# Two-stack transformer kernel: first output tiles after a norm multiplied side by side over k, with four weight units split during the norm

## The chip, the cores and the metric

One core of a Trainium2 chip runs the whole program in one launch. The metric is the device time in microseconds of one execution, as the median of several. Matrix products run on TensorE (PE in the profile, with its weight loads as PEld), elementwise work on VectorE (DVE) and ScalarE (ACT), a few elementwise steps and transfers on GpSimd (POOL), and SyncE (SP) issues nearly all transfers from HBM.

## The reference

Two stacks of two layers work on 256 latent tokens and 256 context tokens of width 1024. All arithmetic is fp32.

```
first_block, layer i:   hl = modulate(x, ml[0], ml[1])            # and hc for the context
                        yl, yc = mlstm_mixer (i=0) or mla_mixer (i=1)
                        x = layer_norm(ALPHA*x + ml[2]*yl)
                        f = conv_ffn(modulate(x, ml[3], ml[4]))   # (silu(conv3(h@w_gate)) * (h@w_up)) @ w_out
                        x = layer_norm(ALPHA*x + ml[5]*f)
second_block, layer l:  z = modulate(rms_norm(x, g1)) @ w_in
                        x = x + mod[2] * token_mixers(z) @ w_out
                        x = x + mod[5] * (relu(modulate(rms_norm(x, g2)) @ w1)**2 @ w2)
return rms_norm(x, final_g)
```

What matters here: eight times a norm and its modulation (or, at the start, the modulation alone) is followed by a product of the modulated activations with a large weight matrix. All 1024 features of a token go into its norm, so no product can start before the norm's sums are complete.

## The kernel before

**Layout.** Activations lie with features on the 128 partitions and tokens on the free axis: a full activation is 8 k-tiles of 128x512, and the latent half alone 8 k-tiles of 128x256. An fp32 product is made of three reduced-precision products: every operand is split into a high part (a rounding copy on ACT, `h_hi`, `w_hi`) and a low part (a subtraction on DVE, `h_lo`, `w_lo`), and PE adds hi·hi, lo·hi and hi·lo in the same PSUM bank.

**Weights.** They arrive in 456 units of up to 128x1024, in the fixed order in which PE uses them. A ring of four (`RING = 4`) holds `raw`, `w_hi` and `w_lo`. ACT makes `w_hi` of unit u (line 883) once the DMA has landed and PE is done with unit u-4; DVE makes `w_lo` (line 1358) and posts `w_split`. `split_to(n)` in both engines' programs splits all units below n; `phase` calls it two units ahead (`LEAD = 2`), so that when a phase ends, two units of the next are split.

**A phase** (`Linear` and the function `linear` on PE) goes over groups of output columns. A group of 256 columns is two output tiles of 128 rows and has two units, one with k = 0 to 3 and one with k = 4 to 7. For each unit PE takes tile m = 0 and then m = 1, with three products for each k. Four PSUM banks are used in turn, tile t in bank t mod 4; a bank is free again when DVE or ACT has read it (`free_dve`, `free_act`).

```
for g in range(len(ph.groups)):
    for c, ks in enumerate(ph.chunks):
        pe.wait_ge(sem("w_split"), u + 1)
        for m in range(ph.tpg):
            for kk, k in enumerate(ks):
                if each and g == 0 and m == 0:
                    pe.wait_ge(sem(each[0]), each[1] + k + 1)
```

With `each`, the first tile of a phase waits for `h_lo` of each k-tile as it comes.

**The phases behind a norm** are `up` (start of the kernel), `f0in0`, `dkv` with `dkr`, `f1in0`, `kv0`, `g0in0`, `kv1` and `g1in0`. `f1in0` and `g1in0` work on the latent half (products of 256 columns), the others on all 512. `f0in0`, `f1in0`, `g0in0` and `g1in0` have 8 or 11 groups; `kv0` and `kv1` have two; `dkv` has one (two tiles) and `dkr` one tile.

**The norms.** In `layer_norm` DVE subtracts the mean from eight tiles (line 1702), ACT squares them (line 900), PE sums the squares over partitions (line 536), ACT takes the logarithm and the exponential of the sum (`root`, lines 910 and 912, with a load of a function table ahead of each), then DVE, ACT and POOL scale and modulate tile by tile, ACT makes `h_hi` and DVE `h_lo` (line 1694). In `rms` the squares are made behind the tiles of the phase before (`squares_behind`) and added up by DVE (line 1668), PE sums them in one product (line 554), `root` follows, and then DVE (1845), ACT (1220) and DVE (1837) make `h_lo`. For `kv0` the squares are made by ACT and summed by PE just ahead of `rms`.

**Behind the first tiles.** In `f0in0` and `f1in0` (`conv_ffn`) DVE runs a three-tap convolution on the even tile (lines 1480 to 1488), which frees its bank; ACT then applies silu (1102) and splits two further units; DVE makes their `w_lo` and multiplies with the odd tile (1746), which frees that bank. In `g0in0` and `g1in0` (`mlp`) ACT applies relu (1123), copies a high part (1117) and splits. In `kv0` and `kv1` ACT copies the tiles (1143) and splits.

**Modulation vectors** are sums of products on DVE (line 1374), one or two instructions of 128x1024 behind the split of a unit. The table `ADA_PACE` says how many of these "macs" go with how many units of a phase; there are 176, taken in a fixed order.

Of the kernel before, what the change touches and what calls it, by code (L numbers as in the profile page):

```python
# [27 lines left out]
P = 128  # L28
# [10 lines left out]
RING = 4  # L39
# [10 lines left out]
ADA_PACE = {"og": (1, 1), "up": (0, 1), "v": (1, 1), "qk": (1, 1), "mo": (1, 1), "f1": (0, 1), "z0": (0, 1), "z1": (0, 1),  # L50
            "g0out0": (1, 1)}

# [7 lines left out]
def rng(full):  # L60
    return slice(0, T) if full else LAT
# [27 lines left out]
def plan():  # L89
# [62 lines left out]
    for u, (ph, g, c, _, _) in enumerate(units):  # L152
        count, every = ADA_PACE.get(ph.name, ADA_PACE.get(ph.name[:2], (1, 2)))
        if u < RING or (u - ph.u0) % every or (todo and todo[0] >= 2 * ADA_LAYER and u < mout + 6):
            continue
        for _ in range(min(count, len(todo))):
            macs.append((u, todo.pop(0)))
# [71 lines left out]
def two_stacks(nc, A):  # L229

    with ExitStack() as ctx:
# [122 lines left out]
        def w_slot(u):  # L354
            return u % RING
# [107 lines left out]
        def _(pe):  # L463
# [20 lines left out]
            def linear(name, hi, lo, ready=(), each=None, behind=None, between=None):  # L484
# [5 lines left out]
                r = rng(ph.full)  # L490
                for g in range(len(ph.groups)):
                    for c, ks in enumerate(ph.chunks):
                        u = ph.u0 + g * ph.nch + c
                        s = w_slot(u)
                        pe.wait_ge(sem("w_split"), u + 1)
                        for m in range(ph.tpg):
                            t = ph.t0 + g * ph.tpg + m
                            if c == 0 and t >= BANKS:
                                freed, n = TILES[t - BANKS]
                                pe.wait_ge(sem(f"free_{freed}"), n)  # L500
# [16 lines left out]
                            if c == ph.nch - 1:  # L517
                                mm.then_inc(sem("tile_done"), 1)
                            elif m == ph.tpg - 1:
                                mm.then_inc(sem("unit_used"), 1)  # L520
                        if between:
                            between(g, c)
                    if behind:
                        behind(g)

            def sum_squares(n, bank, cols, lhs, width):
# [36 lines left out]
            hid = lambda full: (lambda k: hid_hi[:, k, rng(full)], lambda k: hid_lo[:, k, rng(full)])  # L563
            linear("up", *h0, each=("h_lo", 0))
            linear("v", *mx, each=("up_lo", 0))
# [195 lines left out]
            for l in range(2):  # L761
                full = l == 0
                if l == 0:
                    sum_squares(8, 5, slice(0, T), ones[:], T)
                linear(f"kv{l}", *hx(True), each=("h_lo", 8 * (4 + 2 * l)))
                r, n = rng(full), (T if full else CTX)
# [105 lines left out]
        def _(act):  # L872
# [202 lines left out]

            def layer_norm(n, full, col, n_h):

                ln_squares(full, n)
                r = rng(full)
# [53 lines left out]

            layer_norm(0, True, 0, 1)
            conv_ffn("f0", True)
            layer_norm(1, True, 8, 2)


# [59 lines left out]
            only_split("aout")  # L1198
            layer_norm(2, False, 16, 3)
            conv_ffn("f1", False)  # L1200
# [11 lines left out]

            def rms(n_h, full, chunk, par):
# [11 lines left out]
            for l in range(2):  # L1225
                full = l == 0
                r, n = rng(full), (T if full else CTX)
                if l == 0:
                    act.wait_ge(sem("ctx2_in"), 16)
                    act.wait_ge(sem("xb"), 32)  # L1230
                    for t in range(8):
                        square(X[:, t, :], T)
                rms(4 + 2 * l, True, 0, l)
                phase(f"kv{l}", copy_to(lambda i: z[:, 6 + i, :]))
# [106 lines left out]
                squares_behind(f"wo{l}", full)  # L1341
                rms(5 + 2 * l, full, 3, l)
                mlp(f"g{l}", full)
# [3 lines left out]
        def _(dve):  # L1347
# [348 lines left out]

            def layer_norm(n, full, gcol_at, n_h):
# [52 lines left out]

            layer_norm(0, True, 0, 1)
            conv_ffn("f0", 0, True)
            modulation(1, 0, 16)
            modulation(1, 16, 48, 1)
            layer_norm(1, True, 8, 2)
            dve.tensor_scalar(X[:, :, LAT], X[:, :, LAT], ALPHA, None, ALU.mult).then_inc(sem("dve_chain"), 1)
# [65 lines left out]
            residual("aout", False, 1, 2, "tiles")  # L1822
            layer_norm(2, False, 16, 3)
            conv_ffn("f1", 1, False)
# [4 lines left out]

            def rms(n_h, full, par, chunk):  # L1830
                r = rng(full)
                rstd(n_h > 4)

# [42 lines left out]
            for l in range(2):  # L1876
# [7 lines left out]
                rms(4 + 2 * l, True, l, 0)  # L1884
                only_split(f"kv{l}")
# [165 lines left out]
                residual(f"wo{l}", full, l, 2, "squares")  # L2051
                rms(5 + 2 * l, full, l, 3)
                mlp(f"g{l}", full, l)
# [100 lines left out]
```

## Time and profile before

| | us |
|---|---|
| median of 3 runs | 2668.16 (2667.55 to 2668.57) |
| the profiled execution, its own time | 2672.38 |
| its span, first to last instruction | 2670.7 |
| PE busy | 2468.2 (92%) |
| DVE busy | 1603.8 (60%) |
| ACT busy | 1014.4 (38%) |
| mean granted TensorE clock | 0.953 |

PE is busy nearly throughout, the two elementwise engines are not. The granted clock is the share of full speed that PE's clock had; it has the two levels 1.0 (2.4 GHz) and 0.5 (1.2 GHz).

### The profile page before, as it was taken

How to read it: one execution, taken by the hardware profiler on the slowest of the kernel's cores; microseconds unless marked ns; L12 is line 12 of the kernel's file. 1: busy time of each engine (PE TensorE's matmuls, PEld its weight loads, DVE VectorE, ACT ScalarE, POOL GpSimd, SP SyncE). 2: the span in 40 equal slices, each digit the busy share in tenths (PEclk: the TensorE clock that was granted, in tenths of full speed). 3: DMA queues.
4: the chain of work that ended last, by engine and by line, in shares of the span. 5: the costliest groups of instructions: out<-in, count | busy, mean ns of one | idle time of the engine just before them, and what ended most of it. 6: DMA issues, size and time to landing. Idle time of an engine off the chain costs nothing. (4 is left out here: it accounts for less than half of the span.)

```text
span 2670.7 us, 30903 instructions
## 1 busy us (share of the span) xinstructions
PE 2468.2 (92%) x12224; PEld 1975.2 (74%) x12224; DVE 1603.8 (60%) x2603; ACT 1014.4 (38%) x1525; POOL 64.3 (2%) x104
## 2 busy tenths in 40 slices
PE   7999999999998999988989988977899999877997
PEld 4878777766766888866569986655688888766997
DVE  6775755435567757756567663764655443574654
ACT  2322312345424222226345444444332232454543
POOL 0000000100001000002000000000000000000000
PEclk9999999999999999999889999978999999978999
DMA  8355444613343343434225552200235332221553
GB/s 316 100 206 189 159 157 174 236 63 126 129 147 112 139 144 142 142 111 137 71 87 186 187 168 71 79 24 24 104 140 206 135 133 95 91 79 64 174 178 123
DMA packets 95802, 357.15 MB, mean 134 GB/s; under 512 B 10969, under 2 KB 11353, under 8 KB 93353
## 3 DMA queue, kind: packets, MB, share of 16 engines
q1 hardware_dynamic: 93082, 339.37, 36.4%
q0 software_dynamic: 2576, 15.82, 1.6%
q8 instruction: 96, 1.57, 0.2%
q14 instruction: 48, 0.39, 0.0%
HBM read 349.90 MB, written 5.24 MB: 133 GB/s over the span
## 5 line engine op out<-in xcount | busy, mean ns | idle before, releaser
L1358 DVE TENSOR_TENSOR w_lo<-raw,w_hi 128x1024 fp32r<-128x1024 f32 (+1 forms) x456 | 542.9, 1208 | 360.1 <-ACT w_hi L883 359.7
L515 PE MATMUL PS<-h_hi,w_hi 128*128 128x512 f32 (+1 forms) x1904 | 668.8, 351 | 65.3 <-DVE h_lo L1694 22.8
L883 ACT ACTIVATE w_hi<-raw 128x1024 fp32r<-128x1024 f32 (+1 forms) x456 | 461.0, 1041 | 545.2 <-PE PS L515 537.9
L515 PE MATMUL PS<-h_lo,w_hi 128*128 128x512 f32 (+1 forms) x1904 | 661.4, 347 | 0.0
L515 PE MATMUL PS<-h_hi,w_lo 128*128 128x512 f32 (+1 forms) x1904 | 661.0, 347 | 0.0
L515 PEld LDWEIGHTS PS<-h_hi,w_hi 128*128 128x128 f32 x1904 | 365.9, 192 | 131.2 <-issue 56.6
L515 PEld LDWEIGHTS PS<-h_hi,w_lo 128*128 128x128 f32 x1904 | 366.2, 192 | 47.5
L515 PEld LDWEIGHTS PS<-h_lo,w_hi 128*128 128x128 f32 x1904 | 367.0, 193 | 45.2 <-issue 0.5
L515 PE MATMUL PS<-hid_hi,w_hi 128*128 128x512 f32 (+1 forms) x864 | 292.3, 338 | 0.0
L515 PE MATMUL PS<-hid_hi,w_lo 128*128 128x512 f32 (+1 forms) x864 | 292.2, 338 | 0.0
L515 PE MATMUL PS<-hid_lo,w_hi 128*128 128x512 f32 (+1 forms) x864 | 292.2, 338 | 0.0
L1374 DVE SCALAR_TENSOR_TENSOR ada_ring<-ada_ring,crow 128x1024 f32<-128x1024 f32 x176 | 214.6, 1219 | 6.6 <-DMA ada_ring<-in_ada 6.6
L515 PEld LDWEIGHTS PS<-hid_hi,w_hi 128*128 128x128 f32 x864 | 162.6, 188 | 19.8 <-DVE hid_lo L1725 0.2
L515 PEld LDWEIGHTS PS<-hid_lo,w_hi 128*128 128x128 f32 x864 | 162.6, 188 | 19.7
L515 PEld LDWEIGHTS PS<-hid_hi,w_lo 128*128 128x128 f32 x864 | 162.6, 188 | 19.6
L1676 DVE SCALAR_TENSOR_TENSOR xv<-PS,mod,xv 128x256 f32<-128x256 f32 x144 | 65.2, 480 | 186.2 <-PE PS L515 185.8
L515 PE MATMUL PS<-m_lo,w_hi 128*128 128x512 f32 x384 | 152.3, 397 | 0.0
L1374 DVE SCALAR_TENSOR_TENSOR ada_junk<-ada_ring,crow 128x1024 f32<-128x1024 f32 x112 | 136.2, 1216 | 0.0
L515 PE MATMUL PS<-m_hi,w_hi 128*128 128x512 f32 x256 | 103.3, 404 | 7.6 <-DVE w_lo L1358 5.3
L515 PE MATMUL PS<-m_hi,w_lo 128*128 128x512 f32 x256 | 102.3, 400 | 0.0
L515 PE MATMUL PS<-w_hi,m_hi 128*128 128x512 f32 x256 | 101.3, 396 | 1.0 <-DVE wgt L1488 1.0
L515 PE MATMUL PS<-w_lo,m_hi 128*128 128x512 f32 x256 | 101.3, 396 | 0.0
(314 smaller groups left out, 2886.6 us busy)
## 6 DMA issues: line engine op xcount, KB each, us to landing
raw<-in_weights SPq DMA_DIRECT2D x434, 512.0 KB, 4.6
ada_ring<-in_ada SPq DMA_DIRECT2D x176, 512.0 KB, 3.7
raw<-in_weights SPq DMA_DIRECT2D x22, 384.0 KB, 4.1
qk<-in_ada SPq DMA_DIRECT2D x4, 1024.0 KB, 11.1
xv<-in_ada SPq DMA_DIRECT2D x4, 1024.0 KB, 13.1
m_hi<-h_spill POOLq DMA_DIRECT2D x4, 1024.0 KB, 8.3
wgt<-in_x SPq DMA_DIRECT2D x2, 1024.0 KB, 22.6
h_spill<-h_hi POOLq DMA_DIRECT2D x1, 2048.0 KB, 10.0
```

The lines of the kernel that those rows point to most:

```text
L515: mm = pe.matmul(out, a, b, start=(k == 0 and i == 0), stop=(k == ph.k_tiles - 1 and i == 2))
L883: act.activation(w_hi[:, s, 0:w], raw[:, s, 0:w], ACT.Copy).then_inc(sem("w_hi"), 1)
L1358: dve.tensor_tensor(w_lo[:, s, 0:w], raw[:, s, 0:w], w_hi[:, s, 0:w].bitcast(F32), ALU.subtract)\
L1374: dve.scalar_tensor_tensor(out=ada_junk[:] if v < nv - 1 else w, in0=w, scalar=1.0, in1=crow[:, v, :], op0=ALU.mult, op1=ALU.mult, accum_o ...
L1676: ins = dve.scalar_tensor_tensor(out=X[:, i, c], in0=PS[:, t % BANKS, c], scalar=scalar(par, chunk, i, v), in1=X[:, i, c], op0=ALU.mult, o ...
```

## The change

On PE a new function `front` takes over the first one or two groups of each of the eight phases (up to four tiles, one per PSUM bank). It goes over k outside and over the tiles inside for k = 0 to 5 (`OUTER = 6`), and then finishes tile by tile with k = 6 and 7. `dkv` and `dkr` form one front of three tiles; `up` has one group in it. On ACT and DVE four units instead of two are split before the activations of the norm are made: on ACT ahead of the squares in `layer_norm` and ahead of `root` in `rms`, on DVE behind the subtractions of the mean and ahead of the wait for `root`. Macs no longer go with the first four units of such a phase: they leave `f0in0` (11 to 9), `dkv` and `dkr` (2 to 0), `kv0` (2 to 0) and `g0in0` (8 to 6), and go into `f0out0` (6 to 12) and `g0out1` (1 to 3).

```diff
-            "g0out0": (1, 1)}
+            "g0out0": (1, 1), "f0out0": (1, 1)}
+FRONT = {"up": 1, "f0in0": 2, "dkv": 1, "dkr": 1, "f1in0": 2, "kv0": 2, "g0in0": 2, "kv1": 2, "g1in0": 2}
+OUTER = 6
...
-        if u < RING or (u - ph.u0) % every or (...):
+        if u < RING or ph.name in FRONT and u < ph.u0 + RING or (u - ph.u0) % every or (...):
...
-                for g in range(len(ph.groups)):
+                for g in range(FRONT.get(name, 0), len(ph.groups)):
...
+            def front(names, hi, lo, each):
+                r = rng(LIN[names[0]].full)
+                parts = [(LIN[name], g, m) for name in names for g in range(FRONT[name]) for m in range(LIN[name].tpg)]
+                def products(ph, g, m, k):
+                    t, c = ph.t0 + g * ph.tpg + m, k // ph.kc
+                    u = ph.u0 + g * ph.nch + c
+                    if m == 0 and k % ph.kc == 0:
+                        pe.wait_ge(sem("w_split"), u + 1)
+                    if k == 0 and t >= BANKS:
+                        freed, n = TILES[t - BANKS]
+                        pe.wait_ge(sem(f"free_{freed}"), n)
+                    at = k % ph.kc * ph.width + m * P
+                    w = (w_hi[:, w_slot(u), at:at + P], w_lo[:, w_slot(u), at:at + P])
+                    for i, (a, b) in enumerate(((w[0], hi(k)), (w[0], lo(k)), (w[1], hi(k)))):
+                        mm = pe.matmul(PS[:, t % BANKS, r], a, b, start=(k == 0 and i == 0), stop=(k == 7 and i == 2))
+                    if k == 7:
+                        mm.then_inc(sem("tile_done"), 1)
+                    elif m == ph.tpg - 1 and k % ph.kc == ph.kc - 1:
+                        mm.then_inc(sem("unit_used"), 1)
+                for k in range(OUTER):
+                    pe.wait_ge(sem(each[0]), each[1] + k + 1)
+                    for ph, g, m in parts:
+                        products(ph, g, m, k)
+                for ph, g, m in parts:
+                    for k in range(OUTER, 8):
+                        if (ph, g, m) == parts[0]:
+                            pe.wait_ge(sem(each[0]), each[1] + k + 1)
+                        products(ph, g, m, k)
...
-                linear(f"{tag}in0", *hx(full), each=("h_lo", 8 * n_h))
+                front((f"{tag}in0",), *hx(full), ("h_lo", 8 * n_h))
+                linear(f"{tag}in0", *hx(full))
...
-            linear("dkv", *hx(True), each=("h_lo", 16))
-            linear("dkr", *hx(True))
+            front(("dkv", "dkr"), *hx(True), ("h_lo", 16))
... (ACT, layer_norm)
+                if following:
+                    split_to(LIN[following].u0 + RING)
                 ln_squares(full, n)
... (ACT, rms)
+                split_to(LIN[following].u0 + RING)
                 root(RSTD[:, r], 5, r, D, RMS_SUMS.get(n_h))
... (DVE, layer_norm, behind the subtractions of the mean)
+                if following:
+                    split_to(LIN[following].u0 + RING)
                 rstd()
... (DVE, rms)
+                split_to(LIN[following].u0 + RING)
                 rstd(n_h > 4)
```

**PE, start of `g0in0`.** Before, with what each row waits for (names: `PS` is PSUM, the two operands behind the arrow):

```order
L515 MATMUL PS<-h_hi,w_hi 128x512 [waits h_lo,free_dve,w_split]
L515 MATMUL PS<-h_lo,w_hi 128x512
L515 MATMUL PS<-h_hi,w_lo 128x512
L515 MATMUL PS<-h_hi,w_hi 128x512 [waits h_lo]
L515 MATMUL PS<-h_lo,w_hi 128x512
L515 MATMUL PS<-h_hi,w_lo 128x512
L515 MATMUL PS<-h_hi,w_hi 128x512 [waits h_lo]
```

Now, at the same place:

```order
L547 MATMUL PS<-h_hi,w_hi 128x512 [waits free_dve,w_split,h_lo]
L547 MATMUL PS<-h_lo,w_hi 128x512
L547 MATMUL PS<-h_hi,w_lo 128x512
L547 MATMUL PS<-h_hi,w_hi 128x512 [waits free_dve]
L547 MATMUL PS<-h_lo,w_hi 128x512
L547 MATMUL PS<-h_hi,w_lo 128x512
L547 MATMUL PS<-h_hi,w_hi 128x512 [waits free_dve,w_split]
L547 MATMUL PS<-h_lo,w_hi 128x512
L547 MATMUL PS<-h_hi,w_lo 128x512
L547 MATMUL PS<-h_hi,w_hi 128x512 [waits free_dve]
L547 MATMUL PS<-h_lo,w_hi 128x512
L547 MATMUL PS<-h_hi,w_lo 128x512
```

Three products stood between two waits for `h_lo` before; now there are twelve, into four banks, and the third unit of the phase is used right away.

**ACT, norm ahead of `g0in0`.** Before, from the last squares on:

```order
L900 ACTIVATE xv<-xv 128x512 x4
L910 ACT_TABLE_LOAD
L910 ACTIVATE xv<-PS,eps 128x512
L912 ACT_TABLE_LOAD
L912 ACTIVATE xv<-xv 128x512
L1220 ACTIVATE h_hi<-xv,mod 128x256 x16
L883 ACTIVATE w_hi<-raw 128x1024 x2
L1123 ACTIVATE xv<-PS 128x512 x2
L1117 ACTIVATE hid_hi<-xv 128x512
L883 ACTIVATE w_hi<-raw 128x1024 x2
```

Now:

```order
L938 ACTIVATE xv<-xv 128x512 x4
L921 ACTIVATE w_hi<-raw 128x1024 x2
L948 ACT_TABLE_LOAD
L948 ACTIVATE xv<-PS,eps 128x512
L950 ACT_TABLE_LOAD
L950 ACTIVATE xv<-xv 128x512
L1261 ACTIVATE h_hi<-xv,mod 128x256 x16
L1163 ACTIVATE xv<-PS 128x512 x2
L1157 ACTIVATE hid_hi<-xv 128x512
L921 ACTIVATE w_hi<-raw 128x1024 x2
```

The two copies of the third and fourth unit stood behind `h_hi` and now stand between the last square and the table load of the logarithm. The same holds ahead of `kv0`, `kv1` and `g1in0`. The fifth and sixth unit stay behind the first two evacuated tiles.

**DVE, start of `f0in0`.** Before, from the end of the norm on:

```order
L1717 TENSOR_SCALAR xv<-xv 128x4096
L1358 TENSOR_TENSOR w_lo<-raw,w_hi 128x1024
L1374 SCALAR_TENSOR_TENSOR ada_junk,mod_dot<-ada_ring,crow 128x1024
L1374 SCALAR_TENSOR_TENSOR ada_ring,mod_dot<-ada_ring,crow 128x1024
L1358 TENSOR_TENSOR w_lo<-raw,w_hi 128x1024
L1480 TENSOR_SCALAR xv<-PS,vec1 128x512
L1485 SCALAR_TENSOR_TENSOR xv<-PS,vec1,xv 128x2x255
L1488 SCALAR_TENSOR_TENSOR xv<-PS,vec1,xv 128x2x255
L1358 TENSOR_TENSOR w_lo<-raw,w_hi 128x1024
```

Now:

```order
L1760 TENSOR_SCALAR xv<-xv 128x4096
L1521 TENSOR_SCALAR xv<-PS,vec1 128x512
L1526 SCALAR_TENSOR_TENSOR xv<-PS,vec1,xv 128x2x255
L1529 SCALAR_TENSOR_TENSOR xv<-PS,vec1,xv 128x2x255
L1399 TENSOR_TENSOR w_lo<-raw,w_hi 128x1024
L1415 SCALAR_TENSOR_TENSOR ada_junk,mod_dot<-ada_ring,crow 128x1024
L1415 SCALAR_TENSOR_TENSOR ada_ring,mod_dot<-ada_ring,crow 128x1024
L1399 TENSOR_TENSOR w_lo<-raw,w_hi 128x1024
L1789 TENSOR_TENSOR xv<-xv,PS 128x512
```

Two subtractions and a mac are gone from the place between the norm and the first convolution; the fifth unit's subtraction still stands behind that convolution.

## Rows read from the trace of the kernel before

**Rows 1.** Waits of PE, whole kernel: total, times, longest.
```profile
PE PS L515 <- DVE h_lo L1694: 22.8, 6, 7.6
PE PS L515 <- DVE h_lo L1837: 21.4, 5, 5.7
```

**Rows 2.** Timeline of PE, start of `f0in0`: start, duration, [idle before <- what ended it].
```profile
809.01 0.76 PE L515 MATMUL PS<-h_hi,w_hi 128*128 128x512 f32 x1 [7.59 <-DVE h_lo L1694]
809.58 0.63 PE L515 MATMUL PS<-h_lo,w_hi 128*128 128x512 f32 x1
810.00 0.63 PE L515 MATMUL PS<-h_hi,w_lo 128*128 128x512 f32 x1
...
812.93 0.80 PE L515 MATMUL PS<-h_hi,w_hi 128*128 128x512 f32 x1 [0.90 <-DVE h_lo L1694]
```

**Rows 3.** Windows, PE line 515: length, busy (products), clock, DMA share, GB/s.
```profile
809.00:836.10 27.10, 26.19 (x96) 0.86 0.17 59
1205.40:1226.90 21.50, 20.54 (x72) 0.83 0.35 117
1394.10:1408.80 14.70, 14.37 (x96) 0.78 0.21 71
1619.00:1644.30 25.30, 24.71 (x96) 0.93 0.28 105
1914.70:1940.00 25.30, 25.30 (x97) 0.91 0.34 126
2471.70:2485.10 13.40, 13.40 (x96) 0.85 0.35 104
```

**Rows 4.** Windows at full clock, inside `g0in0` (512 columns) and `f1in0` (256).
```profile
1930.00:1960.00 30.00, 30.00 (x130) 1.00 0.50 180
1403.00:1459.00 56.00, 56.00 (x475) 1.00 0.58 186
```

**Rows 5.** Timeline of ACT, norms ahead of `f0in0`, `kv0`, `g0in0` and `g1in0`.
```profile
790.85 1.23 ACT L900 ACTIVATE xv<-xv 128x512 f32<-128x512 f32 x2 [14.14 <-DVE xv L1702]
...
1613.51 0.69 ACT L910 ACTIVATE xv<-PS,eps 128x512 f32<-128x512 f32 x1
...
1907.01 1.28 ACT L910 ACT_TABLE_LOAD   x1
1909.14 0.69 ACT L910 ACTIVATE xv<-PS,eps 128x512 f32<-128x512 f32 x1 [0.84 <-PE PS L554]
...
2466.36 1.28 ACT L910 ACT_TABLE_LOAD   x1
2467.75 0.47 ACT L910 ACTIVATE xv<-PS,eps 128x256 f32<-128x256 f32 x1
```

**Rows 6.** The page, costliest groups: busy, mean ns of one, idle before.
```profile
L883 ACT ACTIVATE w_hi<-raw 128x1024 fp32r<-128x1024 f32 (+1 forms) x456 | 461.0, 1041 | 545.2 <-PE PS L515 537.9
```

**Rows 7.** Timeline of DVE and ACT behind the first tiles of `f0in0`.
```profile
828.06 0.81 DVE L1480 TENSOR_SCALAR xv<-PS,vec 128x512 f32<-128x512 f32 x1
...
830.47 0.63 ACT L1102 ACTIVATE xv<-xv 128x512 f32<-128x512 f32 x1 [6.74 <-DVE xv L1488]
...
832.08 1.23 DVE L1358 TENSOR_TENSOR w_lo<-raw,w_hi 128x1024 fp32r<-128x1024 f32 x1 [1.65 <-ACT w_hi L883]
...
836.65 0.68 DVE L1746 TENSOR_TENSOR xv<-xv,PS 128x512 f32<-128x512 f32 x1
```

**Rows 8.** Timeline of DVE behind the first tile of `f1in0`.
```profile
1404.04 0.54 DVE L1480 TENSOR_SCALAR xv<-PS,vec 128x256 f32<-128x256 f32 x1
...
1407.05 2.36 DVE L1358 TENSOR_TENSOR w_lo<-raw,w_hi 128x1024 fp32r<-128x1024 f32 x2 [1.43 <-ACT w_hi L883]
```

**Rows 9.** Timeline of ACT, a tile of `g0in0`.
```profile
1928.96 0.60 ACT L1123 ACTIVATE xv<-PS 128x512 f32<-128x512 f32 x1 [2.20 <-PE PS L515]
```

**Rows 10.** Timelines behind `dkv` and `dkr`: ACT, then PE.
```profile
1227.14 0.60 ACT L1143 ACTIVATE kr<-PS 128x512 f32<-128x512 f32 x1 [3.01 <-PE PS L515]
...
1236.06 0.39 PE L515 MATMUL PS<-h_hi,w_hi 128*128 128x256 f32 x1 [1.56 <-DVE w_lo L1358]
```

More of the change, by code:

```diff
@@ L153, in plan @@
         count, every = ADA_PACE.get(ph.name, ADA_PACE.get(ph.name[:2], (1, 2)))
-        if u < RING or (u - ph.u0) % every or (todo and todo[0] >= 2 * ADA_LAYER and u < mout + 6):
+        if u < RING or ph.name in FRONT and u < ph.u0 + RING or (u - ph.u0) % every or (todo and todo[0] >= 2 * ADA_LAYER and u < mout + 6):
             continue
@@ L563, in _ @@
             hid = lambda full: (lambda k: hid_hi[:, k, rng(full)], lambda k: hid_lo[:, k, rng(full)])
-            linear("up", *h0, each=("h_lo", 0))
+            front(("up",), *h0, ("h_lo", 0))
+            linear("up", *h0)
             linear("v", *mx, each=("up_lo", 0))
@@ L764, in _ @@
                     sum_squares(8, 5, slice(0, T), ones[:], T)
-                linear(f"kv{l}", *hx(True), each=("h_lo", 8 * (4 + 2 * l)))
+                front((f"kv{l}",), *hx(True), ("h_lo", 8 * (4 + 2 * l)))
                 r, n = rng(full), (T if full else CTX)
@@ L1074, in ln_squares, with layer_norm @@
                 root(RSTD[:, r], 5, r, D)
-            def layer_norm(n, full, col, n_h):
+            def layer_norm(n, full, col, n_h, following=None):
+                if following:
+                    split_to(LIN[following].u0 + RING)
                 ln_squares(full, n)
@@ L1132, in mlp @@
                         squares_behind(f"{tag}out1", full)
-            layer_norm(0, True, 0, 1)
+            layer_norm(0, True, 0, 1, "f0in0")
             conv_ffn("f0", True)
-            layer_norm(1, True, 8, 2)
+            layer_norm(1, True, 8, 2, "dkv")
             def copy_to(aps, full=True):
@@ L1198, in _ @@
             only_split("aout")
-            layer_norm(2, False, 16, 3)
+            layer_norm(2, False, 16, 3, "f1in0")
             conv_ffn("f1", False)
@@ L1211, in squares_behind, with rms @@
                         square(X[:, t, r], T if full else CTX)
-            def rms(n_h, full, chunk, par):
+            def rms(n_h, full, chunk, par, following):
                 r = rng(full)
+                split_to(LIN[following].u0 + RING)
                 root(RSTD[:, r], 5, r, D, RMS_SUMS.get(n_h))
@@ L1232, in _ @@
                         square(X[:, t, :], T)
-                rms(4 + 2 * l, True, 0, l)
+                rms(4 + 2 * l, True, 0, l, f"kv{l}")
                 phase(f"kv{l}", copy_to(lambda i: z[:, 6 + i, :]))
@@ L1341, in _ @@
                 squares_behind(f"wo{l}", full)
-                rms(5 + 2 * l, full, 3, l)
+                rms(5 + 2 * l, full, 3, l, f"g{l}in0")
                 mlp(f"g{l}", full)
@@ L1695, in h_lo_tile, with layer_norm @@
                     .then_inc(sem("h_lo"), 1)
-            def layer_norm(n, full, gcol_at, n_h):
+            def layer_norm(n, full, gcol_at, n_h, following=None):
                 r = rng(full)
@@ L1749, in conv_ffn @@
                     residual(f"{tag}out{half}", full, layer, 5, "tiles" if half else None)
-            layer_norm(0, True, 0, 1)
+            layer_norm(0, True, 0, 1, "f0in0")
             conv_ffn("f0", 0, True)
@@ L1754, in _ @@
             modulation(1, 16, 48, 1)
-            layer_norm(1, True, 8, 2)
+            layer_norm(1, True, 8, 2, "dkv")
             dve.tensor_scalar(X[:, :, LAT], X[:, :, LAT], ALPHA, None, ALU.mult).then_inc(sem("dve_chain"), 1)
@@ L1822, in _ @@
             residual("aout", False, 1, 2, "tiles")
-            layer_norm(2, False, 16, 3)
+            layer_norm(2, False, 16, 3, "f1in0")
             conv_ffn("f1", 1, False)
@@ L1827, in _, with rms @@
             layer_norm(3, False, 24, None)
-            def rms(n_h, full, par, chunk):
+            def rms(n_h, full, par, chunk, following):
                 r = rng(full)
+                split_to(LIN[following].u0 + RING)
                 rstd(n_h > 4)
@@ L1883, in _ @@
                     modulation(3, 16, 48, 1, gains)
-                rms(4 + 2 * l, True, l, 0)
+                rms(4 + 2 * l, True, l, 0, f"kv{l}")
                 only_split(f"kv{l}")
@@ L2051, in _ @@
                 residual(f"wo{l}", full, l, 2, "squares")
-                rms(5 + 2 * l, full, l, 3)
+                rms(5 + 2 * l, full, l, 3, f"g{l}in0")
                 mlp(f"g{l}", full, l)
```

## The prediction

> **What bounds the kernel now.** I read the page first: PE is busy nearly throughout (the table above), so I ask only what lengthens or shortens PE's own sequence. Then the waits of PE: the largest ones on line 515 are for `h_lo`, 44 us in eleven waits [rows 1]. That looks like room for this change. The timeline of PE at `f0in0` says otherwise: 7.59 us of idle lie ahead of the first product, which needs the first `h_lo`, and behind it only one pause of 0.90 us shows [rows 2]. So most of those 44 us end with the first `h_lo`, and no order of products can touch them. The windows over the first groups give the rest [rows 3]: the time that PE needs for them, and its clock meanwhile. Last, the timelines of ACT and DVE around the norms and behind the first tiles, because the change puts work there.
>
> **What the products can gain.** At full clock a product of 512 columns takes 0.233 us and one of 256 takes 0.118 us [rows 4]; at half clock one of 512 takes about 0.43 us [rows 2]. So 96 products take 22.4 us (512) or 11.35 us (256), and the 72 of `dkv` and `dkr` 16.8 us. Every microsecond at half clock adds 1 - 0.233/0.43 = 0.46 us. The length of the half-speed stretch is twice the missing clock times the window [rows 3]: 7.6 us in `f0in0`, 7.3 in `dkv`, 6.5 in `f1in0`, 3.5 in `kv0`, 4.6 in `g0in0`, 4.0 in `g1in0`. Without the pauses the front has no wait left: the third `h_lo` came 3.9 us behind the first [rows 2], about 2 us per tile and less in the latent phases, and twelve products take 2.8 us at full and 5.1 at half clock. I take 4.7 us of half speed for each front, the mean of `f1in0`, `kv0`, `g0in0` and `g1in0`, where PE hardly pauses; the ends are 3.5 and 7.6. A front of 96 then takes 22.4 + 0.46·4.7 = 24.55 us, in the latent phases 13.45, and `dkv` with `dkr` 18.95. Against the windows [rows 3]: `f0in0` 27.1, gain 2.55; `kv0` and `g0in0` 25.3, gain 0.75 each; `kv1` reads like `g0in0`, 0.75; `f1in0` 14.7, gain 1.25; `g1in0` 13.4, none; `dkv` 21.5, gain 2.55. `up` starts when it did and has no pause: none.
>
> Of the 2.55 us of `dkv` not all comes through. Behind it PE waits 1.56 us for a split that stands behind ACT's `root` for the two `ckv` tiles, and that chain starts with the copy of `kr` at 1227.14, 0.2 us after the last product of `dkr` [rows 10]. Now both `ckv` tiles end close to `kr`: the second 1.4 us (six products) before it. ACT then has 0.2 of handover, a copy of 0.6, two squares of 0.6 and a weight copy of 1.04 [rows 5, 6, 9], and reaches `kr` 1.6 us after PE's end. So 2.55 - 1.4 = 1.2 us come through (0 to 1.2). Sum of the gains: 2.55 + 1.2 + 1.25 + 3·0.75 = **7.2 us**. If half speed lasts 7.6 us everywhere this shrinks to about 0; if it lasts 3.5, it is 11.
>
> **What the early splits cost.** In `layer_norm` they are free: ACT idles 14.14 us ahead of the first square [rows 5], and two copies take 2.08 us [rows 6]; DVE's two subtractions of 1.2 us [rows 7] lie in the time in which PE sums squares. In `rms` they are not. The two copies now stand between the last square and the table load. Ahead of `g0in0` the load starts at 1907.01 and the logarithm waits 0.84 us more for PE's sum, to 1909.14 [rows 5]. With 2.08 us of copies in front, the load ends and the logarithm starts at 1907.01 + 2.08 + 1.29 = 1910.38: 1.25 us late. `kv1` has the same sequence: 1.25. Ahead of `kv0` the logarithm has no idle in front of it, the load fills the gap to the last square: 2.08 late. Ahead of `g1in0`: 2466.36 + 2.08 + 1.29 = 2469.73 against 2467.75, 2.0 late. Behind the logarithm stand its exponential, DVE's scaling, `h_hi`, `h_lo`, and PE: all of it shifts. Sum **6.6 us** (0 if ACT hid the copies in a way the rows don't show, 8.3 if none of the 4·2.08 is hidden). DVE's part is hidden by the same wait, and SP's transfers for later units start earlier, which nobody waits for.
>
> The Trainium skill, page "ScalarE: Activation LUTs", section "What ACT_TABLE_LOAD costs", gives a switch of tables 1283 ns for the load and about 1380 ns of drain, 2.66 us in all. The first half agrees with the rows (1.28 us), the second is not seen where logarithm and load stand back to back. By the page the sum would grow by up to four drains, 5.5 us, as an estimate.
>
> **What is late next: the fifth unit.** Its slot is free early (unit one is used up at k = 3), but ACT copies it only behind the first evacuated tile or two. Before, the first tiles ended 11 us (48 products) before the fifth unit was wanted. Now the four tiles end 4.2, 2.8, 1.4 and 0 us before the end E of the front (18, 12, 6 and 0 products; half of that in latent phases). Add 0.2 us of handover.
>
> `f0in0`: convolution from E - 4.0. Before, 4.02 us lay between its start and the fifth unit's `w_lo` [rows 7], which takes 1.2: ready at E + 1.2. PE waits 1.2 us. The multiplication that frees the bank of tile five ended 9.3 us after the convolution began (836.65 + 0.68 - 828.06, the mac between included) [rows 7]: E + 5.3, and PE wants it at E + 1.2 + 2.8 = 4.0: another 1.3. Together 2.5.
>
> `f1in0`: convolution from E - 1.9, 3.01 us to the `w_lo` [rows 8], 1.2 for it: E + 2.3. Cost 2.3.
>
> `g0in0`: relu of tile one ends at E - 2.8 + 0.2 + 0.6 = E - 2.0 [rows 9], copy of the high part 0.6, weight copy 1.04, `w_lo` 1.2: E + 0.8. Cost 0.8. `g1in0`: tile one ends at E - 1.4; relu and high part on half the columns, 0.4 each (estimate from 0.60): E - 1.4 + 0.2 + 0.8 + 1.04 + 1.2 = E + 1.8. Cost 1.8. `kv0` and `kv1`, where no high part comes between: 0.2 each.
>
> Sum **7.8 us** (from 0, if the engines hand over faster than in the old order, to 12, if each evacuation first finishes both tiles of a group). Afterwards PE runs on without a gap in these phases [rows 4], so nothing gives it back.
>
> **The macs.** Three or four microseconds of DVE leave the norms where DVE was not waited for. `f0out0` gets one mac per unit: per group of 15.4 us of PE (66 products) DVE has three splits (3.5), three macs (7) and two evacuations (1.8), 12 in all: hidden, and the transfers per unit are doubled, as in `v` before. Zero; up to 2 us if the transfers run late.
>
> **Sum.** -7.2 + 6.6 + 7.8 = **+7.2 us**. The profiled execution has its own time of 2672.38 (span 2670.7) and would have 2679.6; the median of the runs is 4.2 lower, so I predict 2668.2 + 7.2 = **2675.4 us**, 0.27% slower. About 0.2% (5.3 us) is what a measurement of this kernel can tell from no change.
>
> **The rivals.**
> 1. *Forecast*: both costs come, the products gain what the windows allow. 2671 to 2681; 0.50.
> 2. *The logarithm isn't what the first product waits for.* If something else on the way to `h_lo` has slack, the 6.6 us vanish: +0.6, 2668.8. Against it: PE's first product waits for the first `h_lo` [rows 2], and `root`, scaling, `h_hi` and `h_lo` are a chain in the code, each step made from the one before. 0.18.
> 3. *ACT's queue doesn't decide at either place* (the faster side): place, ACT between last square and fifth unit; price 6.6 + 7.8. If all of it is hidden the 7.2 us of gain stay: 2661.0. It decides from the point at which 12.5 of those 14.4 us are hidden. For it: ACT is idle for most of the span (the table above). Against it: engines work in order, and the rows show what stands behind what. 0.11.
> 4. *The table load isn't over when its row ends.* If four switches that were covered by a wait now cost a further load's length (1.28 us, rows 5), it is 5.1 more: 2680.5. This is the mechanism of the page's drain. 0.08.
> 5. *The clock.* PE now starts later behind a longer idle time. Half speed for 7.6 us everywhere instead of 4.7: 2675.4 + 7 = 2682.5; 0.05. For 3.5 us everywhere: 2671.6; 0.08.
>
> **How the numbers follow.** Slower by over 0.2% (above 2673.5): cases 4, the first of 5 and nine tenths of 1, 0.58. Faster: case 3, 0.10. Within: 0.32. The range reaches down into case 2 and up to case 5, leaving out most of 3 and the extremes: 2664 to 2682; the forecast's own range is 2671 to 2681.
>
> **What would show it.** In the profile of the changed kernel: PE's idle ahead of the first product unchanged in `f0in0`, `dkv` and `f1in0`, and longer by 1.2 to 2.1 us in the other four; two `w_hi` rows between the last square and the table load; no pause inside the fronts; windows of 24 to 25 us (96 products of 512) and 13 to 14 (256); behind each front a wait of PE for `w_lo`, 1.2 us in `f0in0`, 2.3 in `f1in0`, 1.8 in `g1in0`, and one for a bank in `f0in0`. I am wrong if the first products come no later, if the fifth unit is there in time, or if the fronts run at half speed for a different time than before.

## The result and the profile after

The changed kernel takes 2682.56 us in the median (2680.79 to 2684.4, four runs), the kernel before 2667.86 beside it: ratio 1.0045, 95% interval 1.0026 to 1.0064. By the ratio, which compares the two kernels on the same chip, that is 12 us more; the two medians lie 14.7 apart, and a second set of runs (experiment 1) says 11.7. The forecast was 2675.4 with a range up to 2682.0; the median lies 0.56 above its end.

The profiled execution has its own time of 2684.32. Span and mean clock of the core:

```profile
core 0: 2682.6 us, clock 0.951
```

Waits of PE in the changed kernel (total, times, longest). The first two lines answer to [rows 1]; the third is the fifth unit, for which PE did not wait behind a norm before:

```profile
PE PS L547 <- DVE h_lo L1881: 25.3, 4, 7.5
PE PS L547 <- DVE h_lo L1735: 20.5, 3, 7.5
PE PS L519 <- DVE w_lo L1399: 13.5, 6, 5.3
```

The times have shrunk (11 waits for `h_lo` became 7, the pauses inside the groups are gone), the totals have not: 45.8 us against 44.2. The windows of line 547 show the fronts, `f0in0`, `f1in0`, `kv0`, `g0in0`, `kv1` and `g1in0` in turn, to compare with [rows 3]:

```profile
806.13:831.00 24.87, 24.84 (x96) 0.90 0.00 1
...
1390.15:1403.80 13.65, 13.61 (x96) 0.84 0.00 0
1618.51:1643.40 24.89, 24.82 (x96) 0.90 0.00 1
1921.67:1946.80 25.13, 25.12 (x96) 0.89 0.00 1
2294.58:2319.40 24.82, 24.73 (x96) 0.91 0.00 1
2481.25:2495.40 14.15, 14.12 (x96) 0.80 0.01 3
```

PE is busy throughout each of them. What stands behind them, in PE's timeline (behind `f0in0` twice, `dkv`, `f1in0`, `g0in0`, `g1in0`):

```profile
832.20 0.50 PE L519 MATMUL PS<-h_hi,w_hi 128*128 128x512 f32 x1 [1.22 <-DVE w_lo L1399]
836.22 0.50 PE L519 MATMUL PS<-h_hi,w_hi 128*128 128x512 f32 x1 [0.96 <-DVE xv L1789]
...
1231.70 0.39 PE L519 MATMUL PS<-h_hi,w_hi 128*128 128x256 f32 x1 [2.50 <-DVE w_lo L1399]
...
1406.02 0.39 PE L519 MATMUL PS<-h_hi,w_hi 128*128 128x256 f32 x1 [2.26 <-DVE w_lo L1399]
...
1947.41 0.50 PE L519 MATMUL PS<-h_hi,w_hi 128*128 128x512 f32 x1 [0.62 <-DVE w_lo L1399]
...
2496.94 0.39 PE L519 MATMUL PS<-h_hi,w_hi 128*128 128x256 f32 x1 [1.57 <-DVE w_lo L1399]
```

And ahead of them, in ACT's timeline, the two copies that now stand between the last square and the table load (`kv0`, then `g1in0`; compare [rows 5]):

```profile
1609.21 0.63 ACT L938 ACTIVATE xv<-xv 128x512 f32<-128x512 f32 x1 [0.23 <-PE PS L573]
1609.75 1.99 ACT L921 ACTIVATE w_hi<-raw 128x1024 fp32r<-128x1024 f32 x2
1611.75 1.28 ACT L948 ACT_TABLE_LOAD   x1
1613.05 0.69 ACT L948 ACTIVATE xv<-PS,eps 128x512 f32<-128x512 f32 x1
...
2473.78 0.42 ACT L938 ACTIVATE xv<-xv 128x256 f32<-128x256 f32 x1 [1.00 <-DVE xv L1709]
2474.11 1.99 ACT L921 ACTIVATE w_hi<-raw 128x1024 fp32r<-128x1024 f32 x2
2476.11 1.28 ACT L948 ACT_TABLE_LOAD   x1
2477.41 0.47 ACT L948 ACTIVATE xv<-PS,eps 128x256 f32<-128x256 f32 x1
```

The logarithm follows each load at once, without a wait: the load now ends last, where before the sum did or both ended together.

Laying PE's 12224 instructions of both kernels over each other by their number shows a second thing. These places account for some 7 us. Nearly as much more arose between the fifth unit of `kv0` and the sum ahead of `g0in0` (6.9 us), in instructions and waits that the change doesn't touch, and 2.9 us were won ahead of `f0in0`, where nothing but `up` was touched.

### The profile page after: what moved, and what is told of

It is laid out like the page before. It is cut to its first block and busy times, and to the rows that moved or that the text cites. A ratio compares the mean times of both kernels' runs of the same rounds, so it can differ in the third digit from the quotient of the medians.

```text
span 2682.6 us, 30902 instructions
## 1 busy us (share of the span) xinstructions
PE 2468.7 (92%) x12224; PEld 1978.9 (74%) x12224; DVE 1604.3 (60%) x2603; ACT 1015.6 (38%) x1525; POOL 64.5 (2%) x104
## 3 DMA queue, kind: packets, MB, share of 16 engines
q8 instruction: 96, 1.57, 0.2%
## 5 line engine op out<-in xcount | busy, mean ns | idle before, releaser
L519 PE MATMUL PS<-h_hi,w_lo 128*128 128x512 f32 (+1 forms) x1672 | 569.8, 341 | 0.0
L519 PE MATMUL PS<-h_lo,w_hi 128*128 128x512 f32 (+1 forms) x1672 | 569.7, 341 | 0.0
L519 PEld LDWEIGHTS PS<-h_hi,w_hi 128*128 128x128 f32 x1672 | 317.9, 190 | 63.1 <-DVE w_lo L1399 11.3
L519 PEld LDWEIGHTS PS<-h_lo,w_hi 128*128 128x128 f32 x1672 | 318.0, 190 | 38.6 <-issue 0.5
L519 PEld LDWEIGHTS PS<-h_hi,w_lo 128*128 128x128 f32 x1672 | 317.7, 190 | 38.8
L547 PE MATMUL PS<-h_hi,w_hi 128*128 128x512 f32 (+1 forms) x232 | 93.6, 403 | 55.1 <-DVE h_lo L1881 25.3
```

The source lines that it names most:

```text
L519: mm = pe.matmul(out, a, b, start=(k == 0 and i == 0), stop=(k == ph.k_tiles - 1 and i == 2))
L547: mm = pe.matmul(PS[:, t % BANKS, r], a, b, start=(k == 0 and i == 0), stop=(k == 7 and i == 2))
```

## The experiments

Four questions: are the terms of the sum real, do they add up, can both costs be repaired, and where does the rest come from? Intervals are 95%, from the ratio to the kernel before on the same chip.

**1. The changed kernel again.** No edit.

> The changed kernel once more, nothing edited. What is to be told apart: the time of the changed kernel had two levels, 2680.8 and 2684.3 us. If they are a matter of where the half-speed stretches fall in parts that the change doesn't touch, this run's trace, laid over the first one, differs there alone and the fronts, the late first products and the three or four stalls for the fifth unit stand at the same sizes within 0.3 us. If the fronts themselves vary, the difference sits in them. Both expect 2680 to 2685 us, 12 to 17 above the kernel before.

Measured: 2679.44 (five runs), ratio 1.0044 (1.0032 to 1.0057). All waits at the places above stand within 0.05 us of the first trace. What differs is the rest. From the first transpose of `z0` to the sum ahead of `g0in0` (613 products), the windows in PE's view (length, busy, clock) are in the first trace of the changed kernel

```profile
1734.56:1914.02 179.46, 142.28 (x613) 0.80 0.12 42
```

and in the second

```profile
1736.97:1909.61 172.64, 134.61 (x613) 0.85 0.12 43
```

The same instructions of the same kernel take 6.8 us less; PE's idle time there is 0.9 us more and its busy time 7.7 less, at a higher granted clock. So this part moves by itself with where the half-speed stretches fall. The Trainium skill, page "TensorE: Matmul & The Clock Gate", section "Part 1: The HAM clock gate", says that what governs the clock runs freely and isn't reset by a kernel's start, so that the point of change varies from run to run. The two traces agree in that; how much it comes to in this stretch, the 6.8 us say.

**2. The old order of products, all the rest of the change kept.**

```
-                for g in range(FRONT.get(name, 0), len(ph.groups)):
+                for g in range(len(ph.groups)):
...
-                front((f"{tag}in0",), *hx(full), ("h_lo", 8 * n_h))
-                linear(f"{tag}in0", *hx(full))
+                linear(f"{tag}in0", *hx(full), each=("h_lo", 8 * n_h))
... (the same for up, dkv with dkr, and kv0, kv1)
```

> The order of PE's products as before, all the rest of the change kept: the early splits ahead of the root in rms, the moved macs. Theory one (terms add up, the stalls behind the fronts belong to the new order, the late first products to the early splits): the gain of 7.2 and the stalls of about 7.8 go together, so the time is the kernel before plus the late first products, 2.0 + 0.9 + 0.9 + 1.7 = 5.5 to 6.6 us, some 2674; no wait for w_lo of 1 us or more behind the first groups. Rival: the extra 7 us that the trace shows between the attention of layer 0 and g0in0 are a consequence of the late first product of kv0 (another clock from there on): then about 13 above before, 2681. Rival: the new order is what costs: then within 2 us of the kernel before.

Measured: 2677.16, ratio 1.0033 (1.0021 to 1.0046), 8.8 us above before (5.6 to 12.3). The waits for `w_lo` shrink from 13.5 us in six to 7.1 in two (before: 6.9 in two), so the stalls do belong to the new order. Late first products remain: 7.57 us of idle ahead of `kv0` and 5.77 ahead of `g1in0`, but 5.70 and 5.69 ahead of `g0in0` and `kv1`, no more than before. That is 3.7 us of lateness, which the interval of the 8.8 us leaves out: here too the time is higher than the lateness.

**3. ACT's early copies ahead of the last two squares** (ahead of `kv0`: behind the second and third).

```
                     for t in (2 * g - 2, 2 * g - 1) if g else ():
+                        if g == 4 and following:
+                            split_to(LIN[following].u0 + LEAD + 1 + t % 2)
                         act.wait_ge(sem("free_dve"), ph.free0 + t + 1)
...
                         square(X[:, t, :], T)
+                        if t in (1, 2):
+                            split_to(LIN["kv0"].u0 + LEAD + t)
```

> The changed kernel with ScalarE's two early copies in rms moved from behind the last square to ahead of the last two squares, where ScalarE waits for VectorE anyway (ahead of kv0 between the first squares). Theory one: the first product of kv0, g0in0, kv1 and g1in0 comes again as early behind the last sum as in the kernel before, 5.5 to 6.6 us less than the changed kernel. If the extra of the unchanged parts hangs on these late starts, 12 to 13 less. Rival (the logarithm is not what the first product waits for): no change against the changed kernel, because the logarithm's earlier start would not pass through; the chain in the trace contradicts it already, so I expect it at 1 in 20.

Measured: 2668.99 (11 runs), ratio 1.0007 (0.9997 to 1.0017). ACT's timeline ahead of `kv0` has its old form, square, load, logarithm:

```profile
1608.38 0.63 ACT L938 ACTIVATE xv<-xv 128x512 f32<-128x512 f32 x1 [0.35 <-PE PS L573]
1609.03 1.28 ACT L948 ACT_TABLE_LOAD   x1
1610.33 0.69 ACT L948 ACTIVATE xv<-PS,eps 128x512 f32<-128x512 f32 x1
```

The four waits for the first `h_lo` in `rms` fall from 25.3 to 20.4 us in all:

```profile
PE PS L547 <- DVE h_lo L1885: 20.4, 4, 5.6
```

That is 4.9 us less, while the ratio falls by 9.8 us from experiment 1 (uncertain by some 4 us). So the logarithm is what the first product waits for, and perhaps more than its lateness comes back.

**4. The fifth unit ahead of the first evacuation.** On ACT and DVE, in `phase` and `conv_ffn`:

```
-                    split_to(ph.u0 + (g + 1) * ph.nch + LEAD)
+                    split_to(ph.u0 + (g + 1) * ph.nch + LEAD + (g == 0 and FRONT.get(name) == 2))
...
-                    split_to(ph.u0 + ph.nch + LEAD)
+                    split_to(ph.u0 + ph.nch + LEAD + (half == 0))
```

> The changed kernel with the fifth weight unit split on ScalarE and VectorE ahead of the first evacuation instead of behind it (f0in0, f1in0, kv0, g0in0, kv1, g1in0). Theory one: the waits for w_lo behind the fronts go (1.2, 2.3, 0.6, 1.6 us and the small ones), the wait of f0in0 for its bank stays or grows to 1 to 3 us; 5 to 7 us less than the changed kernel. Rival: the evacuations, now 1 to 2.3 us later, become the new wait (the bank of the fifth tile) and give most of it back: 0 to 2 us less.

Measured: 2667.24 (11 runs), ratio 1.0001 (0.9992 to 1.001). The waits for `w_lo` behind the fronts of two groups are gone, and the one for the bank of `f0in0` too. Of 13.5 us in six waits for `w_lo` 8.0 in two remain: the 2.50 behind `dkv`, which this edit leaves alone, and one of 5.5 elsewhere, which the kernel before has too.

```profile
PE PS L547 <- DVE h_lo L1881: 24.4, 4, 7.5
PE PS L547 <- DVE h_lo L1735: 20.5, 3, 7.5
...
PE PS L519 <- DVE w_lo L1399: 8.0, 2, 5.5
```

The stalls of 6.6 us went from where they were. The fifth unit's `w_lo` is now made at 816.16 in `f0in0`, while the front still runs, so it delays no evacuation there. In `f1in0` the rival is partly right: PE waits for the fifth tile's bank instead, in its timeline

```profile
1398.42 0.39 PE L519 MATMUL PS<-h_hi,w_hi 128*128 128x256 f32 x1 [1.12 <-DVE xv L1789]
```

which leaves 5.5 us of repair. By the ratios it brought 11.4, more than these waits explain.

**5. Both repairs, twice.**

> The two repairs together: ScalarE's early copies in rms among the squares, and the fifth unit split ahead of the first evacuation. Theory one (terms add up): the traces of the two single repairs show 4.7 us less of late first products and 6.9 us less of stalls than the changed kernel; together 11.6 less in the terms, which leaves 7.3 - 11.6 = -4.3 us against the kernel before: 2664. The time of single executions spreads by some 5 us around that, with the half-speed stretches in the parts that the change doesn't touch. Rival (the repairs exclude each other: with both, ScalarE is the bound somewhere): a new wait in front of the first products or behind the fronts, and no gain over the better of the two single repairs, 2667.

> The two repairs together once more. The terms say 4.3 us less than before plus what the stretches of the clock do; the first set had 7.4 less, 0.9972. If that stands, 2660 to 2663 again; if 3 us of it were chance, 2664.

Measured: 2661.23 (12 runs), ratio 0.9972 (0.9961 to 0.9983), then 2663.16 (11 runs), ratio 0.999 (0.9981 to 0.9998). Both intervals lie below 1: 7.5 and 2.7 us less than before. This version beats both kernels. Its fronts (`f0in0`, `dkv`'s first 65 products, `f1in0`, `kv0`, `g0in0`, `kv1`, `g1in0`) show what the new order is worth where neither cost falls on them:

```profile
799.31:824.05 24.74, 24.74 (x96) 0.90 0.12 43
1193.32:1210.10 16.78, 16.78 (x65) 0.90 0.18 46
1380.44:1393.70 13.26, 13.26 (x96) 0.85 0.12 40
1604.11:1629.15 25.04, 25.04 (x96) 0.89 0.06 22
1901.44:1926.35 24.91, 24.91 (x96) 0.89 0.12 43
2273.30:2298.30 25.00, 25.00 (x96) 0.89 0.06 22
2459.31:2472.45 13.14, 13.14 (x96) 0.85 0.18 65
```

**6. The macs alone, in the kernel before.**

```
-            "g0out0": (1, 1)}
+            "g0out0": (1, 1), "f0out0": (1, 1)}
...
-        if u < RING or (u - ph.u0) % every ...
+        if u < RING or ph.name in FRONT and u < ph.u0 + RING or (u - ph.u0) % every ...
... (and the table FRONT, which only names the phases here)
```

> The kernel before with the moved macs alone (none in the first four units of the phases behind a norm, one per unit in f0out0). Theory one: they cost nothing, 2668 within 2 us, and no new wait of PE; the cumulated difference of PE's starts stays flat through f0out0. Rival: the changed kernel and its three variants all show a half-speed stretch between kv0 and z0 that the kernel before has not (1.7 us); if the macs caused it, it is here too and the time is 1.7 us up, 2670.

Measured: 2666.88 (12 runs), ratio 0.9998 (0.9988 to 1.0007): nothing that the runs can tell. The profiled execution, however, was its slowest, 2676.47, with no more idle time of PE in all, and lost 8 us more to the reduced clock than the second trace of before. Attention again, same window:

```profile
1730.48:1910.43 179.95, 143.29 (x613) 0.79 0.12 41
```

So the long form of the attention needs no late start at all.

**7. One more unit of `dq` ahead of the root for `ckv`,** on top of both repairs.

```
             phase("dkr", copy_to(lambda i: kr[:, :]))
+            split_to(LIN["dq"].u0 + LEAD + 1)
             root(RSTD, 5, slice(0, T), CTX)
... (the same line on DVE, ahead of its wait for this root)
```

> The two repairs, and one more weight unit of dq copied by ScalarE and VectorE ahead of the root for the two ckv tiles instead of behind it. PE waits 2.1 to 2.5 us for that unit in every variant with the new order, and 1.56 us in the kernel before. Theory one: this wait goes (its chain root, exponential, c_hi, copy, w_lo is 6 us long, and the copy is now ahead of it), and the first product of ukn, which needs ckv_lo about 2 us after the wait, has slack left: 1.5 to 2.5 us less than with the two repairs, 2662. Rival: ukn's first product needs the root's chain, which is now a copy of 1.04 us later, and the wait moves there: 0 to 1 us less.

Measured: 2661.37 (nine runs), ratio 0.9978 (0.9964 to 0.9991); the median with both repairs is 2661.23. In the trace the wait of 2.50 us is gone, and PE waits 1.50 us for ACT's square of a `cq` tile instead:

```profile
1228.61 1.94 PE L573 MATMUL PS<-xv,ones 128*128 128x256 f32 x6 [1.50 <-ACT xv L938]
```

The wait moved, though not to `ukn`, where the rival had it; 1.65 us less of PE's idle time up to `f1in0` remains, which the runs can't tell from nothing.

**8. `kv0` late alone, twice; `g1in0` late alone; the kernel before again.** In the kernel before, two units are split ahead of the root of one `rms`, on ACT and DVE. The edit for `kv0` (for `g1in0`: `n_h == 7` and its name):

```
+                if n_h == 4:
+                    split_to(LIN["kv0"].u0 + RING)
                 root(RSTD[:, r], 5, r, D, RMS_SUMS.get(n_h))
```

> The kernel before with one thing added: ahead of kv0 alone, ScalarE and VectorE split two more units before the root, so that the first product of kv0 comes 1.7 us later and nothing else changes. Theory one (what goes beyond the local terms is where half-speed stretches happen to fall, which differs between executions of one kernel): 2668.2 + 1.7 = 2670, single executions 5 us to either side, and the parts before kv0 differ from the kernel before by as much as those behind. Rival (a late first product drags later half-speed stretches with it, systematically): 4 us or more above before in the median, 2672 and up, and every execution's trace has the attention of layer 0 at its long level.

> The kernel before once more, with a trace of its own. Theory one (the remainder beyond the local terms is where half-speed stretches fall, and that differs between executions of one kernel): the idle time of PE agrees with the first trace within 1 us in every part, and the half-speed time in the heads of layer 0 and in the attention of the pair differs by several us; the time lies between 2664 and 2674. Rival (every kernel has its own fixed places for them): this trace equals the first one to 1 us in all parts.

> The kernel before with the two early splits ahead of the root of g1in0 alone, so that its first product comes 1.7 us later; behind it PE runs at full clock to the end, so that no half-speed stretch is left to move. By the local term alone 2668.5 + 1.7 = 2670.2. The kernel with kv0 late alone was 5.1 us above before in the median where its local term is 1.4 to 1.7. If a late start drags half-speed stretches behind it, this run shows the plain 1.7 (median 2669.5 to 2671), and the repeat of kv0 late alone shows 4 to 6 again. If the copies cost more than the trace shows, this run also comes out 4 to 6 above, 2673 to 2674.

> The kernel with kv0 late alone once more, for a second set of executions and a second trace. If the first set's median (5.1 us above before) was chance, the median comes back to 1.4 to 2 above before, 2670. If the later half-speed stretches follow the start of kv0, it is 4 to 6 above again.

Measured: `kv0` late 2673.74 (12 runs), ratio 1.0022 (1.0011 to 1.0032), and 2672.95 (nine runs), ratio 1.0021 (1.0012 to 1.0031); `g1in0` late 2669.12 (12 runs), ratio 1.0012 (1.0004 to 1.002); before again 2667.97 (11 runs), ratio 1.0001. The first product of `kv0` waits 1.89 us longer in both traces, that of `g1in0` 1.81 us. PE's timeline in the second trace of `kv0` late,

```profile
1614.62 0.77 PE L515 MATMUL PS<-h_hi,w_hi 128*128 128x512 f32 x1 [7.57 <-DVE h_lo L1841]
```

against the second of before:

```profile
1612.13 0.77 PE L515 MATMUL PS<-h_hi,w_hi 128*128 128x512 f32 x1 [5.68 <-DVE h_lo L1837]
```

For `g1in0`, 1.81 us later makes some 2.5: the 96 products behind it ran longer at reduced clock. Before again, then `g1in0` late:

```profile
2467.72:2481.12 13.40, 13.40 (x97) 0.85 0.34 111
```

```profile
2467.46:2481.59 14.13, 14.13 (x96) 0.80 0.11 38
```

The ratio says 3.2 us (1.1 to 5.3), which holds the 2.5. For `kv0` it says 5.9 and 5.6, and both intervals (2.9 to 8.5, 3.2 to 8.3) leave out the 1.9. A late `kv0` costs about 4 us more than its lateness. One execution doesn't show where: the attention of `kv0` late took 178.77 us in the first trace and 172.48 in the second,

```profile
1731.30:1910.07 178.77, 141.61 (x613) 0.81 0.13 45
```

```profile
1731.01:1903.49 172.48, 134.49 (x612) 0.85 0.13 46
```

and in the kernel before again 173.58.

The granted clock of every execution says more. Its mean was 0.9522 and 0.9529 in the two sets of `kv0` late, against 0.9546 and 0.9548 in the kernel before on the same chips. Twice the missing clock times the span, averaged over the executions, makes 13 us (8 to 18) and 10 us (7 to 14) more at half speed; with `g1in0` late it is 1.6 more, with the macs alone 0.3 and in the kernel before again 0.7, each uncertain by 4 to 6. At the prediction's price of up to 0.46 us for each such microsecond, that is enough for the 4 us.

**All runs against one account.** For each traced execution I add the lengths of the touched stretches (each front up to its fifth unit, the second group of `f0in0`, the wait for the fifth tile's bank in `f1in0`, from the sum's first product to the first product in each `rms`) and PE's idle time between `dkv` and `f1in0`, against the mean of the two traces of before:

| kernel | touched stretches | measured by ratio | rest | `kv0` late |
|---|---|---|---|---|
| changed, first | +7.6 | +12.0 | 4.4 | yes |
| changed, again | +6.2 | +11.7 | 5.5 | yes |
| old order | +5.7 | +8.8 | 3.1 | yes |
| fifth unit first | -2.9 | +0.3 | 3.2 | yes |
| `kv0` late alone, twice | +2.7, +2.3 | +5.9, +5.6 | 3.2, 3.3 | yes |
| splits among squares | +0.7 | +1.9 | 1.2 | no |
| both repairs, twice | -6.3, -6.3 | -7.5, -2.7 | -1.2, 3.6 | no |
| both and a `dq` unit | -7.6 | -5.9 | 1.7 | no |
| macs alone | +0.5 | -0.5 | -1.0 | no |
| `g1in0` late alone | +3.7 | +3.2 | -0.5 | no |

The measured column is uncertain by 2 to 5 us in each row, so a row proves little; the groups do more. With a late `kv0` the rest has a mean of 3.8 us, without one of 0.6. The repairs of experiments 3 and 4 differ in this too: only the first ends the lateness of `kv0`. That the fifth unit alone brought 11.4 us against experiment 1, where 9 to 10.5 lie in the touched stretches, is within the uncertainty of two ratios.

## Why the prediction was right, and where its size was off

**Which way.** Slower by more than 0.2%, as forecast: both costs came, at the places named. The size was missed: 12 us by the ratio (7 to 17; 9 to 15 in the second set) instead of 7.2. The touched stretches of the two traces make +7.6 and +6.2, near the sum of the terms, but that is in part luck. In the first trace the gain was 5.3 instead of 7.2, the early splits cost 4.4 instead of 6.6 and the fifth unit 6.8 instead of 7.8, and 1.4 us of waits ahead of the rotations came that no term had: the errors nearly cancel. Beyond all this the measured 12 contain 4 to 5 us that lie outside the touched stretches.

**What the products gain** (7.2). With both repairs: `f0in0` 24.74 against 27.1, `f1in0` 13.26 against 14.7, `g0in0` 24.91 against 25.3, `kv0` and `kv1` 25.0 against 25.3, `g1in0` 13.14 against 13.4, and `dkv` some 2 us through to the wait behind it: 7 us in all. The term stands, with its parts shifted: `dkv` gave more than 1.2, the other 512-column fronts 0.3 to 0.4 instead of 0.75. In the changed kernel itself less came, 5.3 us by the windows of the first trace: `g1in0` took 14.15, longer than before, because its late start brought more time at reduced clock. The prediction had the same 4.7 us of half speed in every front; that step was too simple.

**What `dkv` gives.** PE came to the wait earlier and left it 1.7 us earlier (28.96 us from its first product to 1231.70, before 30.62). Then most of it was lost again, in a way that no step had: ahead of the rotations ACT waited for weights,

```profile
1272.61 1.06 ACT L921 ACTIVATE w_hi<-raw 128x1024 fp32r<-128x1024 f32 x1 [1.76 <-DMA raw<-in_weights]
```

and PE's waits for `qr` and `kr` grew from 0.47 and 5.1 to 1.1 and 5.8 us (1.4 and 5.8 in the second trace). With both repairs they are 0.5 and 5.0 (1.0 and 4.7 in the second trace). How long ACT waits there differs between executions by itself. The two kernels of experiment 8 have the program of the kernel before up to this place; there ACT waits 0.43 us in the first trace of before, 1.03 with `g1in0` late, and 2.00 in the second trace of `kv0` late:

```profile
1272.35 1.06 ACT L883 ACTIVATE w_hi<-raw 128x1024 fp32r<-128x1024 f32 x1 [2.00 <-DMA raw<-in_weights]
```

The two waits of PE make 5.2 to 6.3 us in the twelve other traces and 6.9 and 7.2 in the two of the changed kernel; whether the change has a part in that is not shown.

**What the early splits cost** (6.6). PE's idle time ahead of the first product grew by 1.8 us in `kv0` (forecast 2.08), 0.02 in `g0in0` (1.25), 0.9 in `kv1` (1.25), 1.7 in `g1in0` (2.0): 4.4 us. The mechanism is as told, and experiment 3 takes it away. The step that was mis-sized is the cover in `g0in0`. I read 0.84 us of waiting ahead of the logarithm in [rows 5]. That wait lasts as long as PE's last two products of the sum, and these ran at full clock in that trace. In the changed kernel they ran at half:

```profile
1914.02 2.05 PE L591 MATMUL PS<-xv,ones 128*128 128x512 f32 x2 [3.25 <-DVE xv L1709]
```

In the second trace of before they did too, and there the logarithm waits 1.79 us:

```profile
1904.50 0.69 ACT L910 ACTIVATE xv<-PS,eps 128x512 f32<-128x512 f32 x1 [1.79 <-PE PS L554]
```

That hides nearly both copies. `kv1` is the same case: it was 0.9 us late with the sum's products at full clock (both traces of the changed kernel), and not late with the old order, where they ran at half. One trace gave one value of a cover that has two.

**The fifth unit** (7.8). Measured 1.22 + 0.96 in `f0in0` (forecast 1.2 + 1.3), 2.26 in `f1in0` (2.3), 0.62 in `g0in0` (0.8), 1.57 in `g1in0` (1.8), 0.1 in `kv0` and `kv1` (0.2 each): 6.8 us. Each comes from E minus what the queue had in front of it, and each was met within 0.35 us. Experiment 4 takes them away, but for the bank of `f1in0`, where 1.1 us come back.

**The macs** (0). Nothing, by experiment 6.

**The rivals.** The second (the logarithm isn't awaited) and the third (ACT's queue doesn't decide) fall with experiments 3 and 4. The fourth falls with the rows above: behind the copies the logarithm starts 1.30 us after the load began, as before. The fifth, the clock, is the one that added to the forecast: it held that a later first product stays at half speed longer. In `g1in0` that is shown (0.7 us); in `kv0` the sum of runs says 4 us, and its own front doesn't hold them: with `kv0` late alone it took 25.3 us in both traces, before 25.3 and 25.7.

**What stays open** is how a late `kv0` comes to cost some 4 us beyond its own lateness. That it does was measured twice, and the executions spend 10 to 13 us more at half speed (experiment 8). Where that time lies is not shown. The half-speed stretches of the attention move the same instructions by 6 to 7 us, but in kernels with and without a late `kv0`: in six traces with it the attention was long in three, in eight without it in two. That the late start moves them is only argued.

## What to carry to other kernels

Joining four tiles over k also makes them end together, so everything that waited its turn behind the first tile comes at once. Ask what the engines must have done by the end of the group, and put the next weight unit ahead of the first evacuation; here it took away 5.5 us of waiting, and both repairs together turned 12 us of loss into a gain of 2.7 and 7.5 us in two sets of runs. Early work in a norm is free only where the engine waits: in this kernel between the squares, and not between the last square and the table load. And where costs are a few tenths of a percent, take two traces of the kernel before ahead of the sum: the cover of 0.84 us was 1.79 in the other.

## What the runs showed of the hardware

- The same instructions take different times in executions of one kernel, with almost unchanged waits: the attention of the pair 172.64 and 179.46 us, at a mean granted clock of 0.85 and 0.80. In 14 traces this stretch took 172.5 to 174.3 us nine times and 178.8 to 180.0 five times, and nothing between.
- `up` to `mout`, some 3066 products that no variant orders differently behind `up`, took from 759.7 to 769.0 us (two traces of one kernel, the one with both repairs, differ by 3.7). In the first of these it was

```profile
39.63:799.31 759.68, 733.23 (x3067) 0.99 0.43 158
```

and in the second trace of the changed kernel

```profile
39.45:808.45 769.00, 743.05 (x3066) 0.97 0.43 156
```

- These differences don't cancel in one pair of traces: a single profile can stand nearly 10 us from the median of its kernel (the macs alone: 2676.47 against a median of 2666.88).
